# Tail of all tiles moved beneath the last two experts, with the tokens of experts 30 and 31 finished in a part of their own

## The diff under test

Each expert's rows are written by GpSimd with an indirect DMA straight to the place of their token in `y_d` (first choice in rows 0 to 1023, second in 1024 to 2047; entries without a token are dropped by the bounds check). `y_d` is filled with x beforehand; h is stored a second time in `h_d`. All tiles are read from `y_d` with plain DMAs once experts 0 to 29 have landed, and taken through sum, squares, scaling and output as before. The tokens of experts 30 and 31 (`LATE`) get rows of their own in `ly`: the expert's row, the token's other share, norm and h; two indirect DMAs write them over the output at the end. In the last step parts 6 and 7 of the split stand ahead of the silu and its product. The order of the tail within ScalarE, VectorE and GpSimd changes, and the weights are computed ahead of expert 1. The core of the diff (the old bodies of `shares` and `roots`, and the conditional part, are left out):

```diff
-        dest = at("dest", [P, 2, NT], I32, o + 170.25)
+        idyt = at("idyt", [P, 64], I32, o + 170.75)
...
+        Yt = at("Yt", [P, NT, 2, D], F32, o + 10)
+        hb = at("hb", [P, 2, D], F32, o + 106)
+        ly = at("ly", [P, 2, D], F32, o + 114)
+        hs = [at("hs0", [P, D], F32, o + 162), at("hs1", [P, D], F32, o + 122)]
+        ysq = at("ysq", [P, D], F32, o + 154)
...
-        y_d = dram("y_d", (NCOL * BLK, D))
+        y_d = dram("y_d", (2 * S, D))
+        h_d = dram("h_d", (S, D))
+        w_d = dram("w_d", (2 * S, 2))
...
+        LATE = (E - 2, E - 1)
+        LANDED = [32 if t < N_ADD else 48 for t in range(NT)]
...
+                for y_half in (y_d[0:S], y_d[S:2 * S]):
+                    sp.dma_start(y_half[bass.ts(t, P), :], xrows[bass.ts(t, P), :]).then_inc(Z["s_xr1"], 16)
...
+                sp.dma_start(h_d[t * P:(t + 1) * P, :], hh[:, t % 2]).then_inc(Z[f"s_hst{t % 2}"], 16)
...
-            def residual(t, k):
-                sp.dma_start(hb[:, t - N_ADD], outv[t]).then_inc(s_hb[k], 16)
-            sp.wait_ge(Z["s_plo"], n - 2)
+            def both_shares(t):
+                for k in range(2):
+                    sp.dma_start(Yt[:, t, k], y_d[k * S + t * P:k * S + (t + 1) * P, :]).then_inc(s_Y[t], 16)
+            sp.wait_ge(Z["s_yst"], 16 * LATE[0])
+            for t in range(NT):
+                if t % 2 == 0 and t < 6:
+                    sp.wait_ge(Z["s_plo"], n - 2 + t // 2)
+                if t == 6:
+                    sp.wait_ge(Z["s_pc"], n - 4)
+                both_shares(t)
+                if t >= N_ADD:
+                    sp.dma_start(hb[:, t - N_ADD], h_d[t * P:(t + 1) * P, :]).then_inc(s_Y[t], 16)
             for t in range(N_ADD, NT):
-                residual(t, 0)
+                sp.wait_ge(Z["s_fin"], t + 1)
+                sp.dma_start(outv[t], Yt[:, t, 0]).then_inc(Z["s_hst0"], 16)
+            sp.wait_ge(Z["s_hst0"], 128 + 16 * (NT - N_ADD))
+            sp.wait_ge(s_out, 16 * (N_ADD + 2))
             sp.wait_ge(Z["s_tabd"], 2)
             nov = sp.value_load(ovt[0:1, 0:1], min_val=0, max_val=NOV)
...
-            def y_store(e, row, done):
+            def y_out(e, done):
                 act.wait_ge(Z["s_pc"], done)
                 if not (isinstance(e, int) and e == 0):
                     act.wait_ge(Z["s_yst"], 16 * e)
                 do(yy[:, 0:HALF], A[6][:, :], ACT.Copy)
                 do(yy[:, HALF:D], A[7][:, :], ACT.Copy).then_inc(Z["s_ycp"], 1)
-                act.wait_ge(Z["s_ycp"], e + 1)
-                act.dma_start(y_d[row, :], yy[0:BLK, :]).then_inc(Z["s_yst"], 16)
...
+            yss, ysd = small[:, 8:16], small[:, 16:24]
+            lss, lsd = small[:, 40:42], small[:, 42:44]
+            def square(t, n):
+                if n:
+                    act.wait_ge(Z["s_ysq"], n)
+                act.wait_ge(Z["s_ysum"], n + 1)
+                do(ysq[:], Yt[:, t, 0], ACT.Square, scale=wts[:, 0, t:t + 1], accum_out=yss[:, t:t + 1]).then_inc(Z["s_ysq"], 1)
+            def root(t0, n):
+                act.wait_ge(Z["s_ysq"], n)
+                do(ysd[:, t0:t0 + 2], yss[:, t0:t0 + 2], ACT.Sqrt, scale=1.0 / D, bias=eps).then_inc(Z["s_ysd"], 1)
             a_high(E - 1, 1)
-            y_store(E - 2, bass.ts(E - 2, BLK), 6 * E - 2)
-            y_store(E - 1, bass.ts(E - 1, BLK), 6 * E)
+            y_out(E - 2, 6 * E - 2)
+            square(0, 0)
+            square(1, 1)
+            root(0, 2)
+            act.wait_ge(Z["s_ycp"], E - 1)
+            act.wait_ge(Z["s_wd"], 48)
+            do(ly[:, 0], yy[:], ACT.Copy, scale=lw[:, 0, 0:1]).then_inc(Z["s_ly"], 1)
+            act.wait_ge(Z["s_pc"], 6 * E)
+            do(ly[:, 1, 0:HALF], A[6][:, :], ACT.Copy, scale=lw[:, 1, 0:1])
+            do(ly[:, 1, HALF:D], A[7][:, :], ACT.Copy, scale=lw[:, 1, 0:1]).then_inc(Z["s_ly"], 1)
+            square(2, 2)
+            square(3, 3)
+            root(2, 4)
+            for t0 in (4, 6):
+                square(t0, t0)
+                square(t0 + 1, t0 + 1)
+                root(t0, t0 + 2)
+            for k in range(2):
+                act.wait_ge(Z["s_ysq"], NT + k)
+                act.wait_ge(Z["s_ysum"], NT + k + 1)
+                do(ysq[:], ly[:, k], ACT.Square, accum_out=lss[:, k:k + 1]).then_inc(Z["s_ysq"], 1)
+            act.wait_ge(Z["s_ysq"], NT + 2)
+            do(lsd[:], lss[:], ACT.Sqrt, scale=1.0 / D, bias=eps).then_inc(Z["s_ysd"], 1)
...
-                else:
-                    silu(e, b, 6 * E - 4)
                 h(6)
                 h(7)
+                if last_x:
+                    silu(e, b, 6 * E - 4)
...
-                        last = mm(A[0][:, 0:2 * E], Aoh[:, k, t, :], Mtok[:, k, t].rearrange("p a e -> p (a e)"),
-                                  t == 0 and k == 0, t == NT - 1 and k == 1, skip_group_check=True)
+                        for a in range(2):
+                            last = mm(A[0][:, 0:E], Aoh[:, k, t, :], Mtok[:, k, t, a],
+                                      t == 0 and k == 0 and a == 0, t == NT - 1 and k == 1 and a == 1, skip_group_check=True)
...
+            for t in range(NT):
+                last = mm(A[3][:, 0:E], Aoh[:, 1, t, :], M12[:, 1, t], t == 0, t == NT - 1)
+            last.then_inc(Z["s_slots"], 1)
...
-            def destinations():
...
+            def weights():
                 dve.wait_ge(Z["s_ge"], 2)
                 own.link(V.tensor_reduce(st(W2, 0), gp[:], AX.X, ALU.add))
                 own.link(V.scalar_tensor_tensor(st(W2, 1), st(D21, 0), 1.0, st(W2, 0), ALU.add, ALU.mult))
                 own.link(V.reciprocal(wts[:, 0], st(W2, 1)))
-                more = Chain(dve, Z["s_dve_ov"])
-                dve.wait_ge(Z["s_tabd"], 3)
-                more.link(V.tensor_scalar(st(DST), st(COL), float(-E), None, ALU.add))
+                own.link(V.tensor_copy(wts[:, 1], st(D21, 0)))
+                for k in range(2):
+                    own.link(V.tensor_copy(wpair[:, k, :, k], wts[:, 0]))
+                    own.link(V.tensor_tensor(wpair[:, k, :, 1 - k], wts[:, 0], wts[:, 1], ALU.mult))
+                own.link(V.memset(lw[:], 1.0))
+                own.link(V.tensor_scalar(idm[:], idyt[:, LATE[0]:E], float(S), float(-2 * S), ALU.is_ge, ALU.mult))
+                V.scalar_tensor_tensor(ido[:], idyt[:, LATE[0]:E], float(S), idm[:], ALU.add, ALU.add).then_inc(Z["s_L"], 1)
...
+            weights()
...
-                else:
-                    a_prod(e, b)
                 l_(6)
                 l_(7)
+                if last_x:
+                    a_prod(e, b)
...
+            yss, ysd, yrs, yms = (small[:, 8 * (n + 1):8 * (n + 2)] for n in range(4))
+            lss, lsd, lrs, lms = (small[:, 40 + 2 * n:42 + 2 * n] for n in range(4))
+            def shares(t, landed):
+                dve.wait_ge(s_Y[t], landed)
+                V.scalar_tensor_tensor(Yt[:, t, 0], Yt[:, t, 1], wts[:, 1, t:t + 1], Yt[:, t, 0], ALU.mult, ALU.add).then_inc(Z["s_ysum"], 1)
+            def inverse(chain, ss, sd, rs, ms, squares, root):
+                dve.wait_ge(Z["s_ysq"], squares)
+                chain.link(V.tensor_scalar(ms, ss, 1.0 / D, EPS, ALU.mult, ALU.add))
+                dve.wait_ge(Z["s_ysd"], root)
+                chain.link(V.reciprocal(rs, sd))
+                chain.link(V.tensor_tensor(ms, ms, rs, ALU.mult))
+                chain.link(V.scalar_tensor_tensor(ms, ms, -0.5, rs, ALU.mult, ALU.mult))
+                chain.link(V.scalar_tensor_tensor(rs, ms, 1.5, rs, ALU.add, ALU.mult))
+            def roots(chain, t0, squares, root):
+                ts = slice(t0, t0 + 2)
+                inverse(chain, yss[:, ts], ysd[:, ts], yrs[:, ts], yms[:, ts], squares, root)
+                chain.link(V.tensor_tensor(yrs[:, ts], yrs[:, ts], wts[:, 0, ts], ALU.mult))
+            def scaled(t):
+                return V.scalar_tensor_tensor(Yt[:, t, 0], Yt[:, t, 0], yrs[:, t:t + 1], rows[:, 3], ALU.mult, ALU.mult)
+            def whole(t):
+                own.link(scaled(t))
+                V.tensor_tensor(Yt[:, t, 0], Yt[:, t, 0], hb[:, t - N_ADD], ALU.add).then_inc(Z["s_fin"], 1)
+            def late_sum(k):
+                dve.wait_ge(Z["s_ly"], k + 1)
+                dve.wait_ge(Z["s_oth"], 16 * (k + 1))
+                V.scalar_tensor_tensor(ly[:, k], xg[:, k], lw[:, k, 1:2], ly[:, k], ALU.mult, ALU.add).then_inc(Z["s_ysum"], 1)
+            def late_row(k):
+                own.link(V.scalar_tensor_tensor(ly[:, k], ly[:, k], lrs[:, k:k + 1], rows[:, 3], ALU.mult, ALU.mult))
+                dve.wait_ge(Z["s_wd"], 80)
+                V.tensor_tensor(ly[:, k], ly[:, k], hs[k][:], ALU.add).then_inc(Z["s_fin"], 1)
             a_low(E - 1, 1)
-            destinations()
+            for t in range(3):
+                shares(t, LANDED[t])
+            for t0 in (0, 2, 4):
+                roots(own, t0, t0 + 2, t0 // 2 + 1)
+                for t in (t0, t0 + 1):
+                    scaled(t).then_inc(Z["s_fin"], 1)
```

(139 more changed lines are left out.)

113 lines of the change are left out of this document (38 added, 75 removed).

## What the kernel has to compute

```python
def reference(x, c, ...):                      # one layer, S = 1024 tokens, D = 1024, f32
    ...
    h = h + gt1 * rms_norm(mix, g_post_mix[l])
    hn = rms_norm(h, g_pre_ffn[l]) * (1.0 + sc2) + sh2
    y = hierarchical_moe(hn, ...)              # per token 2 of 32 experts, weights w1, w2:
                                               #   y = w1*f_e1(hn) + w2*f_e2(hn)
                                               #   f_e(x) = (silu(x @ Wg[e]) * (x @ Wu[e])) @ Wd[e], FF = 512
    h = h + gt2 * rms_norm(y, g_post_ffn[l])   # output, 1024 x 1024
```

## Where the time went without the edit

| | |
|---|---|
| time, median of 3 runs | 1426.2 us (1426.15 to 1426.63) |
| profiled execution: own time / span | 1425.32 / 1423.6 us |
| mean granted TensorE clock | 0.972 |
| busy: PE / PEld | 1323.8 us (93%) / 1101.4 us (77%) |
| busy: DVE / ACT / POOL | 988.0 (69%) / 780.5 (55%) / 237.8 us (17%) |
| traffic | 346.03 MB, mean 243 GB/s |

### Its profile

The page is one execution under the profiler, slowest core; times in us unless marked ns, Lnnn a source line. Parts: engine busy times, 40 slices in busy tenths (PEclk is TensorE's granted clock), DMA queues, the critical chain, the costliest instruction groups (busy, mean ns, idle before and its releaser), DMA issues.

```text
span 1423.6 us, 19448 instructions
## 1 busy us (share of the span) xinstructions
PE 1323.8 (93%) x6491; PEld 1101.4 (77%) x6491; DVE 988.0 (69%) x1266; ACT 780.5 (55%) x924; POOL 237.8 (17%) x157
## 2 busy tenths in 40 slices
PE   5899999989999998999999799999999999999950
PEld 5777786878888887787887588888888888888840
DVE  5687780035655665446658798888888888888957
ACT  4621134244444443534323487778888887777833
POOL 0022222111111110343000111111111111112014
PEclk9999999999999999999999899999999999999985
DMA  9446322222222223554354799999999999999959
GB/s 376 172 148 222 119 52 70 93 70 74 71 66 66 66 66 125 186 212 152 119 192 175 249 354 409 410 410 410 410 410 410 410 410 410 410 410 410 410 190 293
DMA packets 196036, 346.03 MB, mean 243 GB/s; under 512 B 12359, under 2 KB 62599, under 8 KB 195997
## 3 DMA queue, kind: packets, MB, share of 16 engines
q1 hardware_dynamic: 179840, 287.25, 54.5%
q0 software_dynamic: 7776, 28.32, 5.7%
q10 hardware_dynamic: 8380, 29.97, 5.2%
HBM read 303.54 MB, written 41.96 MB: 243 GB/s over the span
## 4 chain that ended last, share of the span: by engine, by line
PE 88%; DVE 6%; ACT 3%; DMA 1%; issue 1%; POOL 0%; SPq 0%; ACTq 0%; DVEq 0%
PE bank L882 83%; PE bank L1215 2%; PE bank L1240 1%; DVE el L1857 1%; DMA adab<-in_w_ada_dram 1%; ACT gt L498 1%; DVE yo L1949 1%; DVE acc L1358 1%; DMA Y<-y_d,dest 0%; PE bank L1127 0%; DVE ov L1542 0%; PE bank L894 0%; DVE yo L1932 0%; DVE hnl L1437 0%; POOL Y L2056 0%
## 5 line engine op out<-in xcount | busy, mean ns | idle before, releaser
L1857 DVE TENSOR_TENSOR el<-raw,eh 128x2048 fp32r<-128x2048 f32 x192 | 432.3, 2285 | 50.9 <-ACT eh L498 50.6
L498 ACT ACTIVATE eh<-raw 128x2048 fp32r<-128x2048 f32 x192 | 361.6, 1913 | 52.0 <-DMA raw<-in_w_exp_up_dram 40.6
L882 PE MATMUL bank<-hnh,wh 128*128 128x512 f32 x576 | 231.6, 402 | 5.0 <-DVE hnl L1437 4.5
L882 PE MATMUL bank<-hnh,wl 128*128 128x512 f32 x576 | 228.9, 397 | 0.0
L882 PE MATMUL bank<-hnl,wh 128*128 128x512 f32 x576 | 228.0, 396 | 0.0
L882 PE MATMUL bank<-eh,xTh 128*128 128x512 f32 x512 | 206.5, 403 | 1.4 <-DVE xTl L1861 1.4
L882 PE MATMUL bank<-el,xTh 128*128 128x512 f32 x512 | 200.4, 391 | 0.0
L1984 POOL TENSOR_TENSOR wl<-raw,wh 128x1024 fp32r<-128x1024 f32 x41 | 102.8, 2508 | 481.8 <-ACT wh L498 481.8
L882 PE MATMUL bank<-eh,xTl 128*128 128x512 f32 x512 | 159.1, 392 | 0.0
L882 PEld LDWEIGHTS bank<-hnh,wh 128*128 128x128 f32 x576 | 109.1, 189 | 33.9 <-issue 10.5
L882 PEld LDWEIGHTS bank<-hnh,wl 128*128 128x128 f32 x576 | 109.0, 189 | 21.4
(11 more groups left out here) (285 smaller groups left out, 2065.5 us busy)
## 6 DMA issues: line engine op xcount, KB each, us to landing
raw<-in_w_exp_gate_dram SPq DMA_DIRECT2D x64, 1024.0 KB, 12.6
raw<-in_w_exp_up_dram SPq DMA_DIRECT2D x64, 1024.0 KB, 13.1
raw<-in_w_exp_down_dram SPq DMA_DIRECT2D x64, 1024.0 KB, 11.9
adab<-in_w_ada_dram SPq DMA_DIRECT2D x24, 1024.0 KB, 7.3
y_d<-yy ACTq DMA_DIRECT2D x32, 512.0 KB, 6.0
raw<-in_w_in_dram SPq DMA_DIRECT2D x40, 256.0 KB, 6.0
spill<-gt ACTq DMA_DIRECT2D x20, 512.0 KB, 2.6
raw<-in_w_gate_dram SPq DMA_DIRECT2D x32, 256.0 KB, 4.9
```

The costliest lines, as they stand in the source:

```text
L498: return nc.scalar.activation(out_, in_, f, **kw)
L882: return nc.tensor.matmul(dst, l, r, start=start, stop=stop, **kw)
L1857: V.tensor_tensor(el[:, slot], raw6[slot], eh[:, HOME[slot]].bitcast(F32), ALU.subtract).then_inc(Z["s_plo"], 1)
```

## Measured

The edit cost 0.52% of the run time.

| | before | after |
|---|---|---|
| time, median of 5 runs each | 1426.2 us (1425.18 to 1427.88) | 1434.54 us (1432.7 to 1434.9) |
| ratio to before, 95% interval | | 1.0052 (1.0042 to 1.0063) |
| profiled execution, span | 1423.6 us | 1432.7 us (own time 1434.7 us) |
| last matmul ends | 1375.2 us | 1378.9 us |
| from there to the end of the span | 48.4 us | 53.8 us |

The change made the kernel slower by 8.3 us. Of the 9.1 us between the two spans 3.7 us lie ahead of the end of the last matmul and 5.4 us behind it, where the prediction had 8.3 us to be won (the end of the span at 1415.3 with the last matmul where it was).

A forecast was written before the change was run, and what follows sets the result against it. The serial tail after the last matmul was taken as the bound: fourth pair at 1395.5, late rows at 1405.4 and 1408, two stores, closing and count read end the span near 1415.3; plus 2.6 us gives 1418 us, range 1411 to 1425.

The forecast's parts named there:

- the overlap: Tail of all tiles: six tiles and most of two need nothing from expert 31, so the first pair is scaled about 19 us earlier.
- the late part: End of the tail: two sums, two scalings, two additions, about six passes or 7.7 us, then two indirect stores in series.
- The vector work on the tiles starts near 1369 and scales the first pair at 1375.6: Start of the tail: loads begin near 1360, VectorE about 1369; first pair scaled near 1375.6, not 1394.4, about 19 us earlier.
- 9 MB at 409 GB/s take 22 us and stay ahead of the vector passes: Plain loads of all rows from near 1360: 9 MB at the expert stage's 409 GB/s, 22 us, ahead of VectorE's passes.
- After the fourth pair, at 1395.5, the first late row is ready at 1405.4: VectorE after the fourth pair: late passes 7.7 us, four passes for tiles 6 and 7, roots 1 us; second late row 1408.
- Two stores of 3.6 us and 2.7 us of closing, 9.9 us from the first late row to the end: Kernel's end: two indirect stores in series, 2 x (1.0 + 2.6) us, closing about 1.7 us, overflow count 1 us; end 1415.3.
- Almost nothing of the earlier work shows: Ahead of the tail: weights moved ahead of expert 1 may cost up to 2.5 us, almost nothing of it expected to show.
- The rival: GpSimd's work holds up VectorE by 0.4 us for each expert, 1430 us: Expert stage: thirty scatters with copies hold VectorE some 2.4 us per expert against 2.0 us slack; time 1430; slower 0.07.

## Review

### Why the prediction was wrong

The forecast was 1418 us; measured were 1434.5 us against 1426.2 us before, slower by 8.3 us or 0.4 to 0.6%. The sign was wrong.

**Main cause.** The tokens of the last two experts need a part of their own behind the tail of all tiles, and it costs more than the overlap brings. With this part left out the kernel took 1416.3 us: 10 us are won by the overlap and 18 us lost by the late rows, together the 8 us of the result. Two pieces of the 18 us were taken out singly: 5.4 us for the detour of expert 30's rows through memory (without it the time is 1429.1 us), and 3.1 us for the second of the two indirect stores, which waits for the first (with one store alone 1431.4 us). The rest of the 18 us, about 9.7 us if the pieces add up, was not taken apart; the four scaling and adding passes and two sums on VectorE are 7.6 us by their durations, 2.6 + 2.6 + 2.4.

Against the forecast both halves missed. In the forecast's own terms the overlap was to bring 19 us (the first pair of tiles 19 us earlier, the pace kept) and, as 8.2 us were to remain, the late part was to cost nearly 11. Measured were 10 us brought and 18 us of cost, wrong by 9 and by 7 us. That the overlap brings only 10 us is in part the additions: with the late part left out VectorE had finished the last tile 15.1 us earlier than before, but the DMA engines were busy with additions and stores for 6.3 us more, and the span ended 9.5 us earlier.

Step by step, with the times that the prediction gave and those of the profile. In all the span ended 17.4 us later than forecast (1432.7 against 1415.3): 4.8 us stood at the first pair, 3.4 came on the way to the fourth, 5.7 on the way to the first late row, and 3.5 behind it.

- *The vector work on the tiles starts near 1369 and scales the first pair at 1375.6.* Measured 1380.4, 4.8 us late. 3.7 us are the later end of the expert stage. The rest comes from waiting for loads (0.78 and 1.86 us between the first sums), which began at 1364.3 and not near 1360: expert 29's rows took 6.36 us from the issue of their indirect store to landing.
- *9 MB at 409 GB/s take 22 us and stay ahead of the vector passes.* This step failed. The loads took 34.3 us (1364.3 to 1398.6), and VectorE waited 4.4 us for tile 6. One part is that the rate of the weight stream was taken for a stretch in which accumulating transfers run too: 410 to 415 GB/s before the first two were issued, 273 GB/s from 1386 to 1392. With the additions held back the loads took 30.6 us, landed at 1392.8, and the gap shrank to 0.24 us. So the additions explain 3.7 of the 12 us by which the loads ran over. The larger part was there without them: the traffic had to build up (281 GB/s from 1364.3 to 1370 us), and the last load lands some microseconds after the traffic has run down (share 0.28 from 1388 to 1392.8 us with the additions held back).
- *After the fourth pair, at 1395.5, the first late row is ready at 1405.4.* This is the step that failed most. The fourth pair came at 1403.7, 8.2 us late, and the late row at 1419.3, 13.9 us late. The sum held seven vector passes from the fourth pair to the first late row, roots of 1 us, and no transfer. The passes were sized right: 15.6 us passed, 9.75 without the one long wait, where the prediction had 9.9. But the second late sum needs a chain of its own: all loads landed (1398.6), because expert 30's rows are written to the memory that the loads read; GpSimd's copy of the indices, 0.9 us and as long again until the store starts; 3.42 us until it lands; 7.01 us until the gathered rows are there, beside the additions (3.7 us when the gather was issued ahead of them); in all 13.5 us from 1398.6 to 1412.1. VectorE stood idle for the last 5.85 us of it. Each of these waits could be read in the diff.
- *Two stores of 3.6 us and 2.7 us of closing, 9.9 us from the first late row to the end.* Measured 13.4 us. The first store took 3.98 us to land, the second was issued 4.87 us after the first, and the span ended 7.7 us after that issue, at 1425.0. The Trainium skill, in "DMA: Bandwidth & Descriptors", section "Anatomy of one DMA — SWDGE (gpsimd) path", gives each transfer from GpSimd a fixed part of about 2 us on top of its bytes. The trace agrees in kind: the two stores took 3.98 and 2.7 us from issue to landing, far more than their bytes (the larger moved some 0.27 MB, 54 GB/s over 5 us) would take at 410 GB/s, 0.7 us by estimate. What fills the closing stays open: with the reading of the overflow count and the conditional part moved ahead of the stores the kernel took 1433.1 us, and the closing was again 7.7 us.
- *Almost nothing of the earlier work shows.* The expert stage ended 3.7 us later. 1.7 us stood already at its beginning (821.7 to 823.4 us), of which 1.4 us stood 140 us earlier, before the routing (transposes at 682.4 and 683.75 us). Six variants of the changed kernel have their first such transposes at 821.8 to 824.3 us, so executions differ here by 2.5 us; but none lies before the one profile of the kernel before, so a cost of about 1 us ahead of the routing isn't excluded. The other 2.0 us built up in the expert stage, which took 547.4 us against 545.4 before. That lies within what executions differ by: two variants with the same code in this stage took 545.4 us in it. So what the change itself costs ahead of the tail is open, between nothing and some 1.5 us.
- *The rival: GpSimd's work holds up VectorE by 0.4 us for each expert, 1430 us.* The time came close to it, but not by its mechanism. VectorE's busy time in 1000 to 1150 us is 133.79 us against 133.70 us before, and a pass of the split takes 2288 ns against 2285. Thirty times 0.4 us would be 12 us in the expert stage, which took 2.0 us longer in this profile and no longer in two others. GpSimd's doubled work did not slow VectorE.

The deeper error was to add up vector passes only, in a stretch where three things share the way: VectorE, the DMA engines and the order of writes and reads in memory. When the additions of tiles 0 to 3 were moved behind the loads and the gather, VectorE finished 9.1 us earlier (some 2 us of it an earlier start of that execution), but the time stayed the same (1434.95 us), because the six additions then ended at 1421.9 us and the late stores wait for them. In the same way, in the profile without the detour of expert 30's rows, the late stores waited for tile 7's plain store until 1418 us. The rows of the kernel before could have warned: from 1407 to 1416 us its additions alone kept the DMA engines fully busy (share 1.06) at 211 GB/s. And the engines had room where nothing used it: in the changed kernel their share is 0.20 from 1395 to 1403 us, while the additions of tiles 2 and 3, ready since 1389.3, stood behind the wait for all loads in GpSimd's program. No run issued only these two earlier.

Open are three things: what the 5 us after the last bytes are; why plain stores of experts 0 to 29 saved 4.0 us by the medians, although in their one profile, of a slow execution, neither the end of the expert stage nor that of the loads came earlier; and whether the second stores of h and x cost about 1 us ahead of the routing.

### What to carry to other kernels

Work that is moved beneath the last matmuls pays only if its exceptions are cheap: what the last producers still owe comes as extra passes and transfers at the very end, in series. Count that chain through memory (write lands, read lands, ordered overwrites) before counting engine time, and ask for each store at the end which earlier stores it must not overtake. A rate read from a stretch with plain loads is not the rate of a stretch with accumulating transfers. And look for finished work that stands behind an unrelated wait in its engine's program: it leaves the DMA engines idle first and crowds them later.

### What the runs showed of the hardware

- Accumulating transfers from on-chip memory to the output pass at about half the rate of plain loads here: alone, in the kernel before, 211 GB/s with a DMA share of 1.06, and with two plain stores among them 198 GB/s with a share of 0.96, against 410 to 415 GB/s with a share of 1.03.
- Issuing them beside plain loads slows the stream: 410 to 415 GB/s before and 273 GB/s (share 1.05) after, and the last load took 20.6 us from issue to landing, 16.4 us without them.
- An indirect store of 128 entries, about half of them without a token, took 3.4 us to land on quiet queues and 6.4 us beside the weight stream; a gather of the same kind took 7.0 us beside accumulating transfers and 3.7 us ahead of them.
- From the issue of the last indirect store to the end of the span passed 7.5 to 7.7 us in five kernels and 5.2 us in a sixth; its bytes moved within the first 2.6 us. With a plain store as the last one, before, it was 4.3 us.
